# A first norm whose scale is applied before U and whose shift is added later, as one more tile of U

### Which function is being tuned?

```python
cond = jax.nn.silu(c)
mod = (cond @ w_ada + b_ada)[:, None, :]                 # 2048 -> 6 * 2048
sh1, sc1, g1, sh2, sc2, g2 = jnp.split(mod, 6, axis=-1)

h = rms_norm(x, norm1_w) * (1.0 + sc1) + sh1             # first norm: scale and shift
q, k, v, g, u = jnp.split(h @ w_in, [1024, 2048, 3072, 4096], axis=-1)
ret_out = silu(g) * head_group_norm(retention(rotary(q), rotary(k), v))
ssm_g = gelu(s5_scan(u, ...))                            # 64 groups of 16 channels, state 64
ssm_out = ssm_g * sigmoid(ssm_g @ w_glu + b_glu)
x = x + g1 * (concat([ret_out, ssm_out]) @ w_out)

h = rms_norm(x, norm2_w) * (1.0 + sc2) + sh2
gate, up = jnp.split(h @ w_gate_up, 2, axis=-1)
x = x + g2 * ((silu(gate) * up) @ w_down)
return rms_norm(x, final_norm_w)
```

### What does the change do?

Ada tiles 0 to 3 are now the four of the scale, 4 to 7 the four of the shift; only the first four are worked before U. `modulate` multiplies by the scale alone, for `hp` and `hm`. The shift's tiles A4 to A7 stand in `PROJ` among the U tiles 5 to 15, and behind them a new tile UB multiplies the shift, replicated to 128 rows (`shr`), with U's first weight tile. Its bank is copied to `ubias`, once as it is for the main tokens and once times the mask for the prefix, and `shift_u` adds it to U's first 16 tiles in `utok`. The shift itself is added to `hp` by VectorE before the first KV tile, and to `hm` by ScalarE (`shift_main`) beside the first 12 KV tiles and U tiles 16 to 19, so that the second half of U and all later tiles read the full `h`. A8 to A12 move some tiles back, and the ring's slots, the places of the loads and the order of GpSimd's `c_powers` beside the loads at the start change with them.

```diff
 FIRST = (0, 18, 36)
-ADA = [(s, c) for c in range(4) for s in (1, 0)] + [(s, c) for s in (4, 3, 2, 5) for c in range(4)]
+ADA = [(s, c) for s in (1, 0, 4, 3, 2, 5) for c in range(4)]
 RING = (
-    [("A", 0), ("A", 3), ("A", 6), ("A", 8), ("A", 9), ("U", 1), ("KV", 3), ("A", 16), ("GLU", 0), ("A", 19), ("QK", 2), ("A", 22), ("VG", 3), ("WO", 2)],
-    [("A", 1), ("A", 4), ("A", 7), ("KV", 0), ("A", 10), ("A", 11), ("A", 12), ("KV", 2), ("QK", 0), ("A", 17), ("QK", 1), ("A", 20), ("VG", 2), ("A", 23), ("WO", 0), ("WO", 3)],
-    [("A", 2), ("A", 5), ("U", 0), ("KV", 1), ("A", 13), ("A", 14), ("A", 15), ("VG", 0), ("A", 18), ("VG", 1), ("A", 21), ("QK", 3), ("WO", 1)])
+    [("A", 0), ("A", 3), ("A", 5), ("A", 7), ("A", 8), ("U", 1), ("A", 12), ("KV", 3), ("A", 16), ("GLU", 0), ("A", 19), ("QK", 2), ("A", 22), ("VG", 3), ("WO", 2)],
+    [("A", 1), ("U", 0), ("KV", 1), ("A", 13), ("A", 14), ("A", 15), ("VG", 0), ("A", 18), ("VG", 1), ("A", 21), ("QK", 3), ("WO", 1)],
+    [("A", 2), ("A", 4), ("A", 6), ("KV", 0), ("A", 9), ("A", 10), ("A", 11), ("KV", 2), ("QK", 0), ("A", 17), ("QK", 1), ("A", 20), ("VG", 2), ("A", 23), ("WO", 0), ("WO", 3)])
 SLOT = {tile: i for i, tiles in enumerate(RING) for tile in tiles}
 TURN = {tile: n for tiles in RING for n, tile in enumerate(tiles)}
...
     if kind == "A":
         return s.pe_ada, i + 1
     if kind == "U":
-        return s.pe_u, 16 * (i + 1)
+        return (s.pe_u, 32) if i else (s.pe_ub, 1)
     if kind == "KV":
         return s.pe_kv, 8 * (i + 1)
     if kind == "QK":
...
-PROJ = (run("U", 0, 16) + run("A", 8, 1) + run("KV", 0, 6) + run("A", 9, 1) + run("KV", 6, 6)
-        + run("U", 16, 4) + run("A", 10, 1) + run("U", 20, 6) + run("A", 11, 1) + run("U", 26, 6) + run("A", 12, 1)
-        + run("KV", 12, 10) + run("A", 13, 1) + run("KV", 22, 5) + run("A", 14, 1) + run("KV", 27, 5) + run("A", 15, 1)
+PROJ = (run("U", 0, 6) + run("A", 4, 1) + run("U", 6, 3) + run("A", 5, 1) + run("U", 9, 3) + run("A", 6, 1) + run("U", 12, 4) + run("A", 7, 1) + run("UB", 0, 1)
+        + run("KV", 0, 6) + run("A", 8, 1) + run("KV", 6, 6)
+        + run("U", 16, 3) + run("A", 9, 1) + run("U", 19, 5) + run("A", 10, 1) + run("U", 24, 5) + run("A", 11, 1) + run("U", 29, 3)
+        + run("KV", 12, 6) + run("A", 12, 1) + run("KV", 18, 4) + run("A", 13, 1) + run("KV", 22, 5) + run("A", 14, 1) + run("KV", 27, 5) + run("A", 15, 1)
         + run("QK", 0, 8) + run("VG", 0, 4) + run("A", 16, 1) + run("VG", 4, 4) + run("A", 17, 1) + run("GLU", 0, 16) + run("A", 18, 1)
         + run("QK", 8, 8) + run("A", 19, 1) + run("VG", 8, 8) + run("A", 20, 1) + run("QK", 16, 8) + run("A", 21, 1)
         + run("VG", 16, 8) + run("A", 22, 1) + run("QK", 24, 8) + run("A", 23, 1) + run("VG", 24, 8)
...
         e.wait_ge(s.sgl, i + 1)
     elif kind == "A":
         e.wait_ge(s.ada, i + 1)
+    elif kind == "UB":
+        e.wait_ge(s.ubc, 1)
     else:
         e.wait_ge(s.wm, i + 1)
...
 XB = (3, 4, 5)
+
+SHIFTS = run("KV", 0, 12) + run("U", 16, 4)
 MOD_ACT = (2, 5, 7, 10, 13, 15)
...
-STEPS = (run("A", 8, 1) + kv(0, 1, 3, 4, 6, 7, 9, 10) + run("U", 16, 14),
+STEPS = (run("U", 15, 1) + kv(0, 1, 3, 4, 6, 7, 9, 10) + run("U", 16, 14),
          run("U", 31, 1) + kv(12, 13, 14, 16, 17, 18, 20, 21, 22, 24, 25, 26, 28, 29, 30, 31) + run("QK", 0, 6))
 STEP = {PLACE[tile]: (half, n - 1) for half, tiles in enumerate(STEPS) for n, tile in enumerate(tiles)}
...
-LOADS = {("A", 8): [("A", 9), ("KV", 1)], ("KV", 6): [("U", 1)], ("KV", 8): [("A", 10)], ("U", 20): [("A", 11)], ("U", 26): [("A", 12)],
-         ("KV", 12): [("KV", 2)], ("KV", 16): [("A", 13)], ("KV", 18): [("KV", 3)], ("KV", 22): [("A", 14)], ("KV", 24): [("QK", 0)], ("KV", 27): [("A", 15)]}
+LOADS = {("KV", 0): [("KV", 1)], ("KV", 6): [("U", 1)], ("KV", 8): [("A", 9)], ("U", 19): [("A", 10)], ("U", 24): [("A", 11)],
+         ("U", 29): [("KV", 2)], ("KV", 12): [("A", 12)], ("KV", 16): [("A", 13)], ("KV", 18): [("KV", 3)], ("KV", 22): [("A", 14)],
+         ("KV", 24): [("QK", 0)], ("KV", 27): [("A", 15)]}
 PIECES = [(b, 128 * b, min(512, 1024 - 128 * b)) for b in range(8)] + [(b, 128 * b + 512, 512 - 128 * b) for b in range(4)]
 POFF = [sum(1024 - 128 * x for x in range(b)) for b in range(8)]
...
     c_powers(0)
     load("A", 3); tokens(4)
-    c_powers(1); c_powers(2)
-    load("A", 4); tokens(5)
-    c_powers(3); c_powers(4)
-    load("A", 5); tokens(6)
-    c_powers(5)
-    load("A", 6); tokens(7)
-    c_powers(6)
-    load("A", 7)
-    c_powers(7)
-    load("U", 0)
+    c_powers(1)
+    tokens(5)
+    c_powers(2)
+    tokens(6)
+    c_powers(3)
+    tokens(7); load("U", 0)
+    for cc in range(4, 8):
+        c_powers(cc)
     e.wait_ge(s.bst, 16)
     e.wait_ge(s.clb, 16)
-    for i in range(8, 16):
+    for i in range(8, 12):
         tokens(i)
-    load("A", 8); load("KV", 0)
+    load("A", 4)
+    for i in range(12, 16):
+        tokens(i)
+    load("A", 5); load("A", 6)
     e.wait_ge(s.n1_sq, 16)
     e.wait_ge(s.n1_tr, 32)
     for i in range(2):
         e.memset(t.T[i][:], 0.0).then_inc(s.tz, 1)
+    load("A", 7); load("KV", 0); load("A", 8)
     def prefix_key(n):
         e.wait_ge(s.krot, 2 * n + 2)
...
         elif h == 2:
             load("A", 22); load("QK", 3)
             load("A", 23); load("VG", 3)
-    load("WO", 1); load("WO", 0)
+    load("WO", 0); load("WO", 1)
     gate(3, 0); gate(3, 1)
     e.wait_ge(s.d_xres[7], 16)
...
     done.rt = 0
     def ada(r, a):
-        bank = r % 3 if a >= 8 else a % 2
-        if a >= 8:
+        bank = r % 3 if a >= 4 else a % 2
+        if a >= 4:
             proj_free(e, s, r)
         elif a >= 2:
             e.wait_ge(s.ada, a - 1)
...
     s5_matrices(1)
     ada(None, 2); normed(3)
     s5_matrices(2)
-    ada(None, 3); normed(4)
-    s5_matrices(3); s5_matrices(4)
-    ada(None, 4); normed(5)
+    normed(4)
+    s5_matrices(3)
+    ada(None, 3); normed(5)
+    s5_matrices(4)
+    normed(6)
     s5_matrices(5)
-    ada(None, 5); normed(6)
-    s5_matrices(6)
-    ada(None, 6); normed(7)
-    s5_matrices(7)
-    ada(None, 7)
+    normed(7)
+    s5_matrices(6); s5_matrices(7)
     def u_tile(r, i):
         cg, j = divmod(i, 16)
...
         w = t.ring[landed(e, s, "U", cg)] if j == 0 and blk == 0 else t.ring[SLOT["U", cg]]
         x = t.hm if blk else t.hp
         proj_free(e, s, r)
+        if i == 24:
+            e.wait_ge(s.hms, 16)
         if r < 2:
-            e.wait_ge(s.ada, 7 + r)
+            e.wait_ge(s.ada, 3 + r)
         for kc in range(16):
-            if r == 0:
+            if i == 0:
                 e.wait_ge(s.modp, kc + 1)
-            elif r == 8:
+            elif i == 8:
                 if kc in MOD_ACT:
                     e.wait_ge(s.moda, MOD_ACT.index(kc) + 1)
                 else:
...
             ins = e.matmul(t.b[r % 3][:], x[:, kc, j::8] if blk else x[:, kc, j * 128:(j + 1) * 128], w[:, kc * 512:(kc + 1) * 512], start=(kc == 0), stop=(kc == 15))
         ins.then_inc(s.pe_u, 1)
+    def u_shift(r):
+
+        proj_free(e, s, r)
+        e.wait_ge(s.shr, 1)
+        for kc in range(16):
+            ins = e.matmul(t.b[r % 3][:], t.shr[:, kc, :], t.ring[SLOT["U", 0]][:, kc * 512:(kc + 1) * 512], start=(kc == 0), stop=(kc == 15))
+        ins.then_inc(s.pe_ub, 1)
+
     def kv_tile(r, n):
         h, tt = divmod(n, 8)
         w = t.ring[landed(e, s, "KV", h) if tt == 0 else SLOT["KV", h]]
         proj_free(e, s, r)
         for kc in range(16):
+            if n == 0:
+                e.wait_ge(s.modh, kc + 1)
             ins = e.matmul(t.b[r % 3][:], t.hp[:, kc, tt * 128:(tt + 1) * 128], w[:, kc * 512:(kc + 1) * 512], start=(kc == 0), stop=(kc == 15))
         ins.then_inc(s.pe_kv, 1)
...
             e.wait_ge(s.ub, k)
         if k == 0:
             normed_out(e, s, 30); normed_out(e, s, 31)
+        if k < 16 and k % 4 == 0:
+            e.wait_ge(s.ubz, k // 2 + 2)
         l = 2 * (k % 16)
         for g in range(2):
             for blk in range(2):
...
             kv_tile(r, i)
             if i >= 2:
                 kv_state(i - 2)
+        elif kind == "UB":
+            u_shift(r)
         else:
             ada(r, i)
         s5_after(r)
-        if r < 8:
-            normed(8 + r)
+        if kind == "U" and i < 8:
+            normed(8 + i)
     def qk_tile(r, j):
...
     square(3); normed(3)
     s5_matrices(2)
     square(4); normed(4)
-    s5_matrices(3); s5_matrices(4)
+    s5_matrices(3)
     square(5); normed(5)
+    s5_matrices(4)
+    square(6); normed(6)
     s5_matrices(5)
-    square(6); normed(6)
-    s5_matrices(6)
     square(7); normed(7)
-    s5_matrices(7)
+    s5_matrices(6); s5_matrices(7)
     square(8)
     def tables(k):
...
             e.copy(dst, src).then_inc(s.u, 1)
         else:
             e.activation(dst, src, AF.Copy, scale=t.pmask[:, 0:1]).then_inc(s.u, 1)
+
+    def shift_main(fc):
+
+        if fc == 0:
+            e.wait_ge(s.shr, 1)
+            e.wait_ge(s.pe_u, 16)
```

(74 more changed lines are left out.)

### What did one profiled run look like?

How to read it: one execution, slowest core, us unless ns; L and a number is a source line. 1 busy time by engine, 2 the same in 40 slices (tenths; PEclk the granted TensorE clock), 3 DMA queues, 4 the chain that set the end, 5 groups by cost and what they waited for, 6 DMA issues and landing times.

```text
span 1919.1 us, 24550 instructions; the slowest of 8 cores (1885.0 to 1919.1 us)
## 1 busy us (share of the span) xinstructions
PE 1766.4 (92%) x8880; PEld 851.2 (44%) x8880; DVE 696.2 (36%) x1306; ACT 408.7 (21%) x727; POOL 326.1 (17%) x463
## 2 busy tenths in 40 slices
PE   2467999989999999979989999999999999999996
PEld 0233554544444554535544444444444444444442
DVE  6775457457523432423631111133110001331148
ACT  3234535435412112110440000000000000000012
POOL 6640046246410221310000000000000000000000
PEclk9658999999999999989989999999999999999998
DMA  9999866638897767683075434322284433312633
GB/s 203 201 205 224 159 121 117 133 61 153 161 202 128 143 127 123 127 220 62 17 127 108 84 69 85 66 55 45 42 148 85 87 67 66 68 32 44 114 85 154
DMA packets 42245, 216.85 MB, mean 113 GB/s; under 512 B 19600, under 2 KB 19728, under 8 KB 24720
## 3 DMA queue, kind: packets, MB, share of 16 engines
q0 software_dynamic: 17024, 177.79, 50.3%
q1 hardware_dynamic: 25104, 37.50, 5.8%
HBM read 360.57 MB, written 13.11 MB: 195 GB/s over the span
## 4 chain that ended last, share of the span: by engine, by line
PE 82%; DMA 7%; DVE 5%; SPq 3%; issue 2%; ACT 1%; POOL 0%; DVEq 0%; ACTq 0%; POOLq 0%
PE bank L1129 30%; PE bank L1144 15%; PE bank L1072 6%; PE bank L956 6%; PE bank L833 5%; PE bank L756 5%; PE bank L964 4%; PE bank L841 4%; SPq L464 3%; DMA ring<-w_ada 2%; DMA ring<-w_out 2%; DMA wgu<-w_gu 2%; PE bank L1028 1%; PE bank L1008 1%; DMA T<-ks 1%
## 5 line engine op out<-in xcount | busy, mean ns | idle before, releaser
L1129 PE MATMUL bank<-h2T,wgu 128*128 128x512 bf16 x2816 | 613.2, 381 | 4.2 <-DMA wgu<-w_gu 4.2
L1129 PEld LDWEIGHTS bank<-h2T,wgu 128*128 128x128 bf16 x2816 | 276.6, 98 | 340.1 <-issue 11.0
L1821 DVE TENSOR_TENSOR act<-bank,sgb 128x512 bf16<-128x512 f32 x88 | 60.9, 692 | 552.2 <-PE bank L1129 552.2
L1144 PE MATMUL bank<-wd,act 128*128 128x512 bf16 x1152 | 249.0, 379 | 0.0
L1407 ACT ACTIVATE sgb<-bank 128x512 bf16<-128x512 f32 x88 | 52.5, 597 | 803.6 <-PE bank L1129 803.6
L1144 PEld LDWEIGHTS bank<-wd,act 128*128 128x128 bf16 x1152 | 112.7, 98 | 135.9
L713 POOL DMA_DIRECT2D wgu<-w_gu x44 | 23.2, 528 | 763.8 <-PE bank L1129 676.6
L756 PE MATMUL bank<-ring,crep 128*128 128x512 bf16 x384 | 102.0, 426 | 40.1 <-DMA ring<-w_ada 40.1
L1828 DVE TENSOR_TENSOR dt<-bank,g2bc 128x512 f32<-128x512 f32 x96 | 66.4, 691 | 175.4 <-PE bank L1144 173.7
L841 PE MATMUL bank<-ring,hp 128*128 128x512 bf16 x512 | 119.8, 388 | 6.5 <-DMA ring<-w_kv 6.5
L964 PE MATMUL bank<-ring,hm 128*128 128x512 bf16 x512 | 115.1, 379 | 0.0
(11 more groups left out here) (214 smaller groups left out, 1785.0 us busy)
## 6 DMA issues: line engine op xcount, KB each, us to landing
ring<-w_ada POOLq DMA_DIRECT2D x24, 2048.0 KB, 17.5
wgu<-w_gu POOLq DMA_DIRECT2D x44, 1024.0 KB, 8.7
wd<-w_dn POOLq DMA_DIRECT2D x8, 2304.0 KB, 17.9
xs<-xp POOLq DMA_DIRECT2D x8, 1024.0 KB, 35.2
ring<-w_kv POOLq DMA_DIRECT2D x4, 2048.0 KB, 23.9
ring<-w_qk POOLq DMA_DIRECT2D x4, 2048.0 KB, 24.9
ring<-w_vg POOLq DMA_DIRECT2D x4, 2048.0 KB, 24.4
ring<-w_out POOLq DMA_DIRECT2D x4, 2048.0 KB, 17.3
```

The costliest lines, as they stand in the source:

```text
L1129: ins = e.matmul(t.b[i % 8][:], t.wgu[f % 3][:, j, kc, :], t.h2T[kc][:, g * 512:(g + 1) * 512], start=(kc == 0), stop=(kc == 15))
L1144: ins = e.matmul(t.b[i % 8][:], t.act[fi][:, tt * 128:(tt + 1) * 128], w[:, fi, :], start=(fi == 0), stop=(fi == n - 1))
L1821: e.tensor_tensor(t.act[q // 2][:, (q % 2) * 512:(q % 2) * 512 + 512], t.b[ffn_index(part, 2 * q + 1) % 8][:], t.sgb[k % 2][:], op=ALU.mul ...
```

### What were the times without the change?

| | |
|---|---|
| median of 3 runs | 1917.09 us |
| lowest run | 1914.65 us |
| the profiled execution's own time | 1920.37 us |
| its span (slowest core) | 1919.1 us |
| TensorE busy | 1766.4 us (92%) |
| VectorE busy | 696.2 us (36%) |
| ScalarE busy | 408.7 us (21%) |
| GpSimd busy | 326.1 us (17%) |

### What was predicted before the run?

What counts was when TensorE's first KV tile can begin and the work put off by then: 26 - 10.4 - 3.5 - 8 = 4 us, plus 6 for KV weights, less 1, about 9 gained: 1908 us, range 1888 to 1926.

### What happened to the run time?

Run time stayed within half a per cent, up by 0.48%.

| | before | after |
|---|---|---|
| median of 14 runs each | 1917.78 us | 1929.75 us |
| lowest run | 1913.27 us | 1920.63 us |
| ratio after/before, 95% interval | | 1.0048 (1.0031 to 1.0066) |
| spans of the eight cores in the profiled execution | 1885.0 to 1919.1 us | 1908.8 to 1932.4 us |

The kernel became slower, where 9 us less were forecast.

What follows compares the result with a forecast made beforehand.

Steps and rivals of the forecast that it cites:

- 3.5 us for UB: Ahead of the first KV tile: the added tile UB costs another 3.45 us of TensorE time.
- the serial pieces: Around UB: last ada tile's reduction and copy ahead; eviction, mask and first additions behind; estimated 4 us each.
- 1 for lost additions: Behind KV: the shift's additions on ScalarE and VectorE fit into idle time, with perhaps 1 us lost.
- U starts near 148 us: U's first tile: starts near 148 us, not four ada tiles earlier, as VectorE's S5 matrices stay.
- The main half of U starts 26 us earlier: U tiles needing all main tokens: start near 193 us instead of 219, 26 us earlier.
- 22 us of put-off tiles and serial pieces, less A8: Main half of U to first KV tile: 10.4, 3.5 and 8 us added; A8 moves behind KV, no gain.
- 10.4 for three ada tiles: Between U tiles of the main half: three put-off shift tiles at full cost, 3 x 3.45 = 10.4 us.
- 6 us from the third KV weights, 1 us lost to the additions: KV: weights loaded three U tiles earlier save 6 of a 6.5 us wait; additions behind KV lose perhaps 1.

### Why the kernel became slower: too much for the main half of U, too little for what stands behind it

**The main cause.** The shift's later addition costs more than the early start of U brings. With UB and VectorE's additions to U's tiles and the prefix tokens left out, and all else as changed, the kernel took 0.9977 of the time before, not 1.0048: 13.6 us less, give or take 4 to 5. Without the addition the change would be 4.4 us faster than before (0.0023 of 1917.8; 1.5 to 7.5 by the interval); with it, it is 9.2 slower. The addition stands where TensorE has nothing else to do: the reduction of the last shift tile, the copy to 128 rows, UB, its eviction, the mask and the first sums must follow one another, and the first KV tile follows them all. On one core they took 14 us, from 243.6 to 257.6, with two matmul tiles at or near the half clock, 6.48 and 6.16 us instead of 3.62; on three cores, where UB ran at the full clock, 10.9 us.

This price was not the surprise: the prediction had 3.5 us for UB, 8 for the serial pieces and 1 for lost additions, 12.5 in all. What it had set against it came only in part. On the cores 0 to 5 of the profiled executions, which ran U at the full clock or near it before and after, the first gate tile came 9.6 us later, where the prediction's terms add up to 9 us earlier. Of these 19 us, 12.5 are missing at the start of U's main half, 2.5 between that and the first KV tile, 8.2 from there to the first QK tile, and 4.4 came back behind it.

**"U starts near 148 us" was right:** it started at 141 to 143 us instead of 175 to 178 (the 183.48 us that the prediction read off the chain of waits is U's second tile). VectorE's S5 matrices set it: VectorE was busy for 15.35 of 20 us in the stretch from 60 to 80 us, and the scaling of the prefix tokens, which U's first tile waits for, follows in its program directly behind the last of the matrices, at 134.5 us on one core.

**"The main half of U starts 26 us earlier" is the step that failed most.** It started 12.0 us earlier (206.1 instead of 218.1, mean of eight cores; 13.5 over the six). The prediction let the main tokens follow the S5 matrices and did not count what the transfers must carry beside them. Their first load was issued 19.2 us earlier (136.8 instead of 156.0, mean of eight cores), the last one 15.3 us earlier (180.4 instead of 195.7). Between the two, as the trace shows, the stores of S5's matrices and the first shift tile's 2 MB go out in the same microseconds. A store of 32 KB issued at 141.8 us was waited for until 164.9, and the buffer of the main tokens could not be written before. The Trainium skill's "DMA: Bandwidth & Descriptors" (section "Issuing engines are not separate DMA queues") says that transfers started by different engines run on the same 16 DMA engines and interleave; the 23 us of this store agree with that. With the stores put ahead of most of the token loads that wait was gone, but the main half started at 203.1 us, only 3.0 earlier (1.4 over the six cores), since TensorE then waited for the tokens: 16.7 us for normed tokens between 140 and 206 us on one core. So the stores took turns with the tokens' own transfers as the limit; removing one uncovers the other.

One thing that no run tested may have a part in this crowding. The windows of core 4 from 110 to 130 us, before and then after (length, each engine's busy time, granted clock, share of the transfers, GB/s):

```profile
110.00:130.00 20.00, 14.32 (x90) 7.74 (x91) 14.75 (x15) 8.35 (x11) 8.27 (x6) 0.50 1.00 212
110.00:130.00 20.00, 9.23 (x77) 5.71 (x74) 16.49 (x15) 11.24 (x15) 11.93 (x8) 0.59 0.16 60
```

The transfers, full before, were nearly idle after on all eight cores (0.08 to 0.16). The ring's slot for the first shift tile was free from about 77 us on this core, when the matmuls of the ada tile ahead of it ended, but GpSimd's program issues its load at 137.9 us, behind four loads of main tokens. What moving it into the idle stretch would bring is open.

**"22 us of put-off tiles and serial pieces, less A8" was right where the clock was full.** From the main half of U to the first KV tile 54.5 us passed instead of 32.7, 21.8 more; the prediction's terms, 10.4 for three ada tiles, 3.5 for UB and 8 for the serial pieces, less 3.45 for the ada tile A8, which moved behind the first KV tile, make 18.4. On the three cores where UB ran at the full clock the stretch grew by 16.8 to 18.5 us. On four others it grew by 21 to 25, with UB at 5.1 to 6.5 us (two of them ran the main half itself at a lower clock, 0.82 from 205 to 245 us), and on core 2 by 30.7, where TensorE waited 13.8 us instead of 4.1 because the load of `iota`, which VectorE needs ahead of UB's eviction, came late. On core 4 the granted clock fell behind TensorE's waits of 3.1 and 4.1 us: it was 0.68 from 243 to 260 us and 0.77 from 250 to 270, and 1.00 in both before the change. The Trainium skill's "TensorE: Matmul & The Clock Gate" (Part 1, "What's actually happening") gives 1.2 GHz as the rate of an idle array and 2.4 of a busy one; the tile times agree with these two levels, 405 and 226 ns for a matmul. A filler of matmuls in an earlier, longer wait changed nothing in the total (1.0057, interval 1.0027 to 1.0088), so the low clock of two cores in that earlier stretch is not the cause; the clock around UB was not tested by itself and is counted here with the serial pieces.

**"6 us from the third KV weights, 1 us lost to the additions" kept the first half and missed the second.** The wait for the KV weights, 4.5 to 6.5 us on the eight cores, did go. In its place came waits of 1.0, 1.2, 1.2, 0.9 and 0.6 us for VectorE and ScalarE, whose programs now hold the additions, and for GpSimd, and on three cores waits of 4.2 to 6.2 us for ada weights (2.1 to 2.3 on four cores before); the first KV tile itself, behind a wait, took 5.3 to 6.2 us instead of 3.62. From the first KV tile to the first QK tile the kernel took 7.1 us more, where A8 is 3.45. With UB and VectorE's additions left out that stretch was 4.0 us shorter (260.3 instead of 264.3), though two cores then waited 13.4 and 14.7 us in it for S5's first block.

**Not seen in the prediction:** from the first QK tile to the first gate tile the kernel gained 4.5 us (456.0 instead of 460.4; 4.4 over the six cores), and the wait of 1.5 to 7.2 us for the output projection's weights, on seven cores before, is gone. No run took the swap of those two loads by itself, so that this is its effect is read from the traces only.

**The put-off ada tiles by themselves** can't be priced by taking them away. With one matmul instead of 16 in the shift's tiles the kernel took 1.0069 (1.0053 to 1.0085), no less than the 1.0048 of the change. A second chain ends near the first KV tile: from the last main token's transposes SyncE loads S5's first matrices, then `iota`, then two tables, and VectorE needs these for the scan's first phases and the first KV tile. With the short tiles `iota` came at 255 to 261 us and TensorE waited 22 to 26 us. With `iota` moved to the front as well, the first KV tile came 11 us earlier than with `iota` moved alone, but TensorE then waited 12 to 17 us for the tables on six cores, and the ratio was 1.0024 against 1.0032. Moving `iota` alone gave 1.0032 (1.0017 to 1.0048), not to be told from the change. What taking the tiles away would bring if this chain were out of the way was not tried and stays open.

### What carries over to other kernels?

When a dependency is made to come later, price the place where it comes back: count work that ran free in a stretch bound by transfers at its full time where the matrix engine is busy; and a copy, a matmul and an eviction that must follow one another cost the waits and the clock behind them too. An earlier issue of loads is worth only what the shared transfers leave: list what else, stores and small loads among it, goes out in the same microseconds, and look for a stretch just ahead in which the transfers now stand idle. And before a chain is shortened, look for the second one that ends a few microseconds behind it, for it takes the gain.

### What did the runs show of the hardware?

The time that SyncE's queue took to issue a group of eight small loads (4 to 32 KB each) was 5.27 and 16.55 us on one core of the changed kernel, 48.00 with the short ada tiles and 29.65 with these and the early `iota`; what the other queues moved meanwhile differed, and which part of it held the queue up was not tested. Two cores of the changed kernel's profiled execution ran U at a granted clock of 0.78 from 170 to 205 us, the other six at 0.94 to 0.99, with the same program and waits of nearly the same length (15.8 and 16.7 us, against 11.8 to 15.2).
